# Retention norms of six units: squares summed by two products with minus ones, the root as exponential of a logarithm

**Trace summary.** The page is one execution under the profiler, slowest core; times in us unless marked ns, Lnnn a source line. Parts: engine busy times, 40 slices in busy tenths (PEclk is TensorE's granted clock), DMA queues, the critical chain, the costliest instruction groups (busy, mean ns, idle before and its releaser), DMA issues.

```text
span 1317.2 us, 18039 instructions
## 1 busy us (share of the span) xinstructions
PE 1289.7 (98%) x6874; PEld 1106.0 (84%) x6874; DVE 941.3 (71%) x1415; ACT 580.2 (44%) x889; POOL 357.4 (27%) x262
## 2 busy tenths in 40 slices
PE   5999999999999999999999999999999999999997
PEld 5998888778898888888888878888888988888887
DVE  7765654796777558888678888776785577776663
ACT  1422322321264347666422587653452477734441
POOL 1200210055620004655434221122115322221122
PEclk9999999999999999999999999999999999999999
DMA  9565666537725620111234311213533111212111
GB/s 376 171 199 180 187 201 193 158 117 204 234 79 153 174 87 21 41 52 51 88 122 142 112 65 64 96 53 110 154 97 115 65 64 65 95 55 75 64 64 64
DMA packets 35093, 155.18 MB, mean 118 GB/s; under 512 B 6848, under 2 KB 9024, under 8 KB 23744
## 3 DMA queue, kind: packets, MB, share of 16 engines
q1 hardware_dynamic: 35008, 154.04, 36.9%
HBM read 151.92 MB, written 2.10 MB: 117 GB/s over the span
## 4 chain that ended last, share of the span: by engine, by line
PE 88%; DVE 5%; issue 3%; ACT 1%; POOL 1%; DMA 1%; SPq 0%; DVEq 0%; POOLq 0%; ACTq 0%
PE bank L971 25%; PE bank L973 24%; PE bank L972 24%; PE bank L1334 2%; PE bank L1319 1%; PE bank L1338 1%; PE bank L1179 1%; DVE keep L2477 1%; PE bank L1510 1%; PE bank L1537 1%; PE bank L1535 1%; DMA ada_first<-adat 1%; PE bank L1307 1%; PE bank L1306 1%; PE bank L978 1%
## 5 line engine op out<-in xcount | busy, mean ns | idle before, releaser
L971 PE MATMUL bank<-h_lo,w_hi 128*128 128x512 f32 (+1 forms) x1064 | 407.1, 383 | 0.7 <-DVE k_both L2045 0.5
L973 PE MATMUL bank<-h_hi,w_hi 128*128 128x512 f32 (+1 forms) x1064 | 402.5, 378 | 0.0
L972 PE MATMUL bank<-h_hi,w_lo 128*128 128x512 f32 (+1 forms) x1064 | 402.2, 378 | 0.0
L1883 DVE TENSOR_TENSOR w_lo<-w_raw,w_hi 128x2048 fp32r<-128x2048 f32 (+2 forms) x91 | 207.1, 2275 | 75.6 <-ACT w_hi L1557 75.4
L971 PEld LDWEIGHTS bank<-h_lo,w_hi 128*128 128x128 f32 x1064 | 200.2, 188 | 37.6 <-issue 1.8
L973 PEld LDWEIGHTS bank<-h_hi,w_hi 128*128 128x128 f32 x1064 | 200.1, 188 | 37.7
L972 PEld LDWEIGHTS bank<-h_hi,w_lo 128*128 128x128 f32 x1064 | 200.3, 188 | 36.3 <-issue 0.2
L1557 ACT ACTIVATE w_hi<-w_raw 128x2048 fp32r<-128x2048 f32 (+2 forms) x91 | 166.7, 1832 | 89.7 <-PE bank L973 72.9
L1925 DVE SCALAR_TENSOR_TENSOR acc<-ada_raw,cond_four,acc 128x1024 f32<-128x1024 f32 x62 | 87.5, 1411 | 3.9 <-DMA ada_raw<-adat 1.0
L1685 ACT ACTIVATE tmp<-bank 128x512 f32<-128x512 f32 x48 | 28.8, 600 | 112.3 <-PE bank L973 111.1
L2477 DVE TENSOR_TENSOR_SCAN keep<-keep,rmats 128x127 f32<-128x127 f32 (+2 forms) x64 | 57.8, 942 | 1.0
(11 more groups left out here) (359 smaller groups left out, 2688.1 us busy)
## 6 DMA issues: line engine op xcount, KB each, us to landing
w_raw<-wt SPq DMA_DIRECT2D x83, 1024.0 KB, 5.5
ada_raw<-adat SPq DMA_DIRECT2D x256, 128.0 KB, 2.9
ada_first<-adat SPq DMA_DIRECT2D x16, 512.0 KB, 12.2
ada_raw<-adat SPq DMA_DIRECT2D x32, 256.0 KB, 5.7
w_raw<-wt SPq DMA_DIRECT2D x8, 640.0 KB, 3.9
spare_raw<-wt SPq DMA_DIRECT2D x3, 1024.0 KB, 5.1
x<-xt SPq DMA_DIRECT2D x4, 512.0 KB, 15.5
out<-outf SPq DMA_DIRECT2D x16, 128.0 KB, 1.8
```

Of the source, the lines that this page charges most:

```text
L971: pe.matmul(dst, ah, bl, start=start, stop=False, skip_group_check=True)
L972: pe.matmul(dst, al, bh, start=False, stop=False, skip_group_check=True)
L973: return pe.matmul(dst, ah, bh, start=False, stop=stop, skip_group_check=True)
L1883: dve.tensor_tensor(w_lo[wb[T]][:, 0:n], w_raw[wb[T]][:, 0:n], f(w_hi[wb[T]][:, 0:n]), ALU.subtract).then_inc(w_lo_done, 1)
```

**Timings so far.**

| what | value |
|---|---|
| median of 3 runs | 1319.26 us (1318.76 to 1321.21) |
| the profiled execution's span | 1317.2 us; the time of that execution by itself is not given |
| TensorE busy | 1289.7 us, 98% of the span |
| VectorE, ScalarE, GpSimd busy | 71%, 44%, 27% |
| granted TensorE clock, mean | 0.998 of full speed |
| 903 to 975 us (units 4 to 7 of layer 2) | TensorE 71.41 of 72.00 us, VectorE 54.38, ScalarE 29.80 |
| 975 to 993 us (end of unit 7, layer 2) | TensorE 17.77 of 18.00 us, VectorE 14.20, ScalarE 9.69 |
| consecutive 128x512 products, start to start | 0.22 to 0.23 us (busy 0.39 us each, since they overlap) |
| ScalarE, 128x512 from a bank (L1685) | 600 ns |
| VectorE, 128x512 product or difference (L2540, L2547) | 684 ns |

**Reference program.**

```python
def retention(q, k, v):
    ...
    o = (o_inner + o_cross).reshape(b, h, s, v.shape[-1])
    mu = jnp.mean(o, axis=-1, keepdims=True)
    var = jnp.mean(jnp.square(o - mu), axis=-1, keepdims=True)
    return (o - mu) * lax.rsqrt(var + EPS)

def hybrid_layer(x, c_act, norm_g, w_ada, b_ada, w_in, w_out, pos):
    ...
    y_ret = merge_heads(y_ret) * jax.nn.silu(rg)
    ...
    y = jnp.concatenate([y_ret, y_sb], axis=-1) @ w_out
    return x + gate[:, None, :] * y
```

**Patch.** For units 4, 5 and 6 of each of the two layers (six of eight norms) the squares are split into a high and a low fp32r part, both are multiplied by a 128x128 matrix of minus ones, which gives the negative sum on all partitions of bank 7 at once, and ScalarE takes exp(-0.5 ln(sum/128 + eps)) of all 512 columns into an SBUF tile. The column sums, the root, the reciprocal and the transposes of these units fall away. Unit 7 keeps them.

```diff
@@ plan_steps
-                if sub == 0 and norm:
-                    steps.append(dict(op="stat_bcast", **norm))
-                    steps.append(dict(op="ret_norm", l=l, u=a - 1, s=norm["stat"]))
-                    norm = None
+                if sub == 0 and a > SP_PAIRS:
+                    steps.append(dict(op="ret_sum", l=l, u=a - 1))
+                    steps.append(dict(op="ret_norm", l=l, u=a - 1))
...
             if a >= SP_PAIRS:
-                norm = stat(P, 1, False, "ret2", 7, (7,))
+                steps.append(dict(op="ret_squares", l=l, u=a))
...
         T = begin(late_ada=True, late_low=True)
-        out_part(0, 1, 2, 3)
-        steps.append(dict(op="stat_bcast", **norm))
-        steps.append(dict(op="ret_norm", l=l, u=6, s=norm["stat"]))
+        out_part(0, 1)
+        steps.append(dict(op="ret_sum", l=l, u=6))
+        out_part(2, 3)
+        steps.append(dict(op="ret_norm", l=l, u=6))
@@ TensorE
+                elif op == "ret_sum":
+                    g = 8 * (d["l"] - 2) + d["u"]
+                    pe.wait_ge(rsq_lo_done, SUMMED[d["l"], d["u"]])
+                    pe.wait_ge(mixf_done, g)
+                    minus_ones = rmats[:, 1, :]
+                    pe.matmul(bank[:, 7, :], minus_ones, ret_sq_lo[:], start=True, stop=False, skip_group_check=True)
+                    pe.matmul(bank[:, 7, :], minus_ones, ret_sq_hi[:], start=False, stop=True,
+                              skip_group_check=True).then_inc(rsum_full, 1)
@@ ScalarE
-                        if r >= 1:
+                        if u > SP_PAIRS:
+                            act.wait_ge(rsum_full, SUMMED[l, u - 1])
+                        elif l > 2:
                             act.wait_ge(stc_done, cols_full(RET_STAT[r - 1]))
-                        act.activation(ret_sq[:], bank[:, 5 + r % 2, :], ACT.Square).then_inc(rsq_done, 1)
+                        ins = act.activation(ret_sq[:], bank[:, 5 + r % 2, :], ACT.Square)
+                        if u < 7:
+                            ins = act.activation(ret_sq_hi[:], bank[:, 5 + r % 2, :], ACT.Square)
+                        ins.then_inc(rsq_done, 1)
+                elif op == "ret_sum":
+                    act.wait_ge(rsum_full, SUMMED[d["l"], d["u"]])
+                    act.wait_ge(mixf_done, 8 * (d["l"] - 2) + d["u"])
+                    link(act.activation(ret_sd[:], bank[:, 7, :], ACT.Ln, scale=-1.0 / P, bias=col("eps", 1)))
+                    act.activation(ret_sd[:], ret_sd[:], ACT.Exp, scale=-0.5).then_inc(rsd_done, 1)
@@ VectorE
+                elif op == "ret_squares":
+                    dve.wait_ge(rsq_done, RH * (d["l"] - 2) + d["u"] - SP_PAIRS + 1)
+                    dve.tensor_tensor(ret_sq_lo[:], ret_sq[:], f(ret_sq_hi[:]), ALU.subtract).then_inc(rsq_lo_done, 1)
                 elif op == "ret_norm":
                     k = d["u"] - SP_PAIRS
                     g = 8 * (d["l"] - 2) + d["u"]
-                    dve.wait_ge(stb_done, d["s"] + 1)
+                    dve.wait_ge(ro_full, RH * (d["l"] - 2) + k + 1)
+                    if d["u"] == 7:
+                        dve.wait_ge(stb_done, d["s"] + 1)
                     dve.wait_ge(chunk_taken, taken(AG_CHUNK[g] + 1))
                     dve.wait_ge(mixf_done, g)
                     link(dve.tensor_tensor(mixf[:, k, :], bank[:, 5 + k % 2, :], ag[:, g % 2, :], ALU.mult))
-                    dve.tensor_tensor(mixf[:, k, :], mixf[:, k, :], bank[:, 7, :], ALU.mult).then_inc(mixf_done, 1)
+                    if d["u"] == 7:
+                        factor = bank[:, 7, :]
+                    else:
+                        dve.wait_ge(rsd_done, SUMMED[d["l"], d["u"]])
+                        factor = ret_sd[:]
+                    dve.tensor_tensor(mixf[:, k, :], mixf[:, k, :], factor, ALU.mult).then_inc(mixf_done, 1)
```

More of the change, by code:

```diff
@@ L553, in build @@
         ret_sq = place("ret_sq", [P, S], F32, s_at)
+        ret_sq_lo = place("ret_sq_lo", [P, S], F32R, s_at)
+        ret_sq_hi = place("ret_sq_hi", [P, S], F32R, s_at + 2 * KB)
+        ret_sd = place("ret_sd", [P, S], F32, s_at + 4 * KB)
         o_other = place("o_other", [P, S], F32, s_at + 2 * KB)
@@ L693, in build @@
         rsq_done = sem("rsq_done")
+        rsq_lo_done = sem("rsq_lo_done")
+        rsum_full = sem("rsum_full")
+        rsd_done = sem("rsd_done")
         m_hi_done = sem("m_hi_done")
@@ L817, in build @@
         stats = [d for d in steps if d["op"] == "stat_cols"]
-        RET_INDEX = {d["stat"]: i for i, d in enumerate(d for d in stats if d["lhs"] == "ret2")}
+        RET_INDEX = {d["stat"]: RH * (i + 1) - 1 for i, d in enumerate(d for d in stats if d["lhs"] == "ret2")}
+        SUMMED = {(l, SP_PAIRS + i): (RH - 1) * (l - 2) + i + 1 for l in (2, 3) for i in range(RH - 1)}
         RET_STAT = {i: s for s, i in RET_INDEX.items()}
```

**Effect.** Run time went up by 0.58%.

| | median us | range | runs |
|---|---|---|---|
| before | 1319.01 | 1318.47 to 1321.21 | 4 |
| changed | 1327.25 | 1326.72 to 1327.31 | 4 |

The ratio is 1.0058, 95% interval 1.0043 to 1.0072: slower by 0.6%. The profiled execution took 1327.28 us, with a span of 1325.5 us.

What follows compares the result with a forecast made beforehand. TensorE was taken to bound the kernel where the change acts. Each layer gains 1.6 us in units 4 and 5 and loses 2.3 to 2.8 at its end, 2 us worse over two layers: 1321.0 us, between 1315.0 and 1324.0.

Steps and rivals of the forecast that it cites:

- a layer lose 2.3 to 2.8 us at its end: End of each layer: the loss there, against 1.6 us gained before; 1 us worse a layer, 2 us for two.
- TensorE bounds the kernel, and the new norm saves some 0.8 us in units 4 and 5: Units 4 and 5: two products of 0.45 us replace some 1.2 us on TensorE, saving 1.6 us a layer.
- ScalarE's extra work is hidden in units 4 and 5: Units 4 and 5: the extra Square, logarithm and exponential, 0.6 us each, fall into ScalarE's idle time.
- Unit 6 is different: Unit 6: the logarithm begins behind the weight copy, after 983.87, so the second product moves from 983.59 to 986.4, 2.8 us.
- the length of ScalarE's chain there: Unit 6, after 983.87: one table load of 1.28 us and two operations of 0.6 us, factor at about 986.4.
- TensorE stands still for the transposes of unit 7: End of a layer: later VectorE work and the root's table reload move these transposes from 988.71 to about 991; TensorE waits.
- TensorE's standstill: End of a layer: TensorE idles until unit 7's transposes at about 991; the layer loses 2.3 to 2.8 us there.
- VectorE, 0.35 us longer: Unit 6: VectorE sets when unit 7's values product starts, so the 0.8 us that unit 6 saves is lost.

**Why the prediction was right in its place and wrong in its size.**

The prediction was 1321.0 us, between 1315.0 and 1324.0, some 2 us slower than before. It was 1327.25 us, 8.2 us slower. It had a layer lose 2.3 to 2.8 us at its end; the two forms of unit 6's norm differ by 11.8 us in two layers, 5.9 us a layer.

The main cause of the measured outcome: for unit 6, the last norm but one of each layer, ScalarE has to do table load, logarithm, table load, exponential in the few microseconds before TensorE needs unit 7's squares. TensorE stands still for 3.2 us in each layer, and its clock then drops to half. With the norm of unit 6 put back alone, the kernel took 1315.4 us instead of 1327.3, against 1319.3 before. With a plain scaling in place of logarithm and exponential, so that the factor is wrong but no table is loaded for it, it took 1317.6 us.

- **TensorE bounds the kernel, and the new norm saves some 0.8 us in units 4 and 5.** Right. The new norm in those units alone saved 3.86 us in four norms, 0.96 us each. The products with minus ones are cheap: 0.24 us apart, like their neighbours.
- **ScalarE's extra work is hidden in units 4 and 5.** Right, and there even two table loads are hidden. From 903 to 975 us TensorE is busy for 71.40 us of 72, where it was 71.41, while ScalarE's busy time went from 29.80 to 37.24 us.
- **Unit 6 is different, because its logarithm stands behind the weight copy, and TensorE will stand still for unit 7.** Right as to the place; this is where the loss is. The step that failed is the length of ScalarE's chain there, "a table load of 1.28 us, and then two operations of 0.6 us". The trace has two loads of 1.28 us, one ahead of the logarithm and one ahead of the exponential, and operations of 0.69 and 0.63 us. From the start of the weight copy to the product with the factor it is 5.95 us, where the prediction's numbers give 4.4. With the second load gone, the wait of TensorE went from 3.2 to 2.0 us and the kernel took 1323.0 us, which is inside the range that was given, 1315 to 1324.
- **TensorE stands still for the transposes of unit 7, which come late by way of VectorE.** The wait was another. The transposes carry none; TensorE waits one step earlier, before unit 7's column sums, for ScalarE's squares, and these stand in ScalarE's order behind the high part of unit 6, which needs the late product. From that product's start to the column sums it is 1.95 us (986.14 to 988.09).
- **TensorE's standstill was counted as its length and nothing more.** The slow clock is the second term that was missing. After the standstill the granted clock was 0.50 for 6.8 us in layer 2 and for 3.4 us in layer 3, where it was 1.00 before. With the gap filled by 13 products that nobody reads the clock stayed at 1.00 and the kernel was 4.3 us faster, 1323.0 us.
- **VectorE, 0.35 us longer, takes away what unit 6 saves, since it sets when the values product of unit 7 starts.** Right in what it costs, wrong in how. In layer 2 it is 10.02 us before and 10.04 us now from the value transposes of unit 7 to that values product (972.99 to 983.01, 971.39 to 981.43), so the saving is lost. But the values product no longer waits. The subtraction for the low squares (0.67 us, at 977.38) stands in VectorE's order behind six splits of mixed channels, and TensorE waits 1.0 us for it in each layer, before the two products with minus ones. The squares had been ready since 967.2 us; no run moved the subtraction forward.

The sum, from the timelines: six norms at 0.96 us, with unit 6 taken to save as much as units 4 and 5, give 5.8 us. Against it stand the gaps between where TensorE's next instruction would have begun and where it did, 1.17 and 3.35 us in layer 2 (976.94 to 978.11, 984.74 to 988.09) and 1.16 and 3.40 us in layer 3, 9.1 us in all, and the slow clock, 4.6 us by the spans of the profiles with and without the filling products (1325.5 and 1320.9). That is 7.9 us of the 8.2 measured. The slow clock is the least certain term: the medians give 4.3 us, and half of the 10.2 us spent at half clock is 5.1 us.

The two causes are tied: the shorter the chain, the shorter the standstill, and with 0.5 us of it the clock did not fall at all. So the two table loads of unit 6, 2.56 us a layer or 5.1 us in both, cost 9.7 us.

The Trainium skill, "ScalarE: Activation LUTs", section "Table sets: the hidden batching unit", says that a logarithm followed by an exponential takes one table load, since one set has both. The trace here does not agree: it shows 12 loads for the six pairs, and the measurement decides. The same page of the Trainium skill, section "What ACT_TABLE_LOAD costs", gives 1283 ns for the load and 2.66 us with a drain. The first agrees (1283 ns in all twelve), the second does not: from the end of the logarithm at 984.10 to the start of the exponential at 985.41 it is 1.31 us.

**What to carry to other kernels.**

A cheaper form of a step that is repeated is worth what it saves only where its chain is hidden; at the end of a stage, where the next step waits for it, count the whole chain on every engine it crosses, and where it holds a logarithm and an exponential, count a table load for each until a trace shows otherwise. Here the new form in four of the six places gave 3.9 us, and in all six it lost 8.2. When a TensorE that hardly stood still begins to wait, look at the granted clock behind the wait: here that cost 4.3 us on top of 9.1 us of gaps, about half as much again.

**What the runs showed of the hardware.**

- A standstill of TensorE of 3.2 us was followed by the lower clock level, 0.50, for 6.8 us in layer 2 and for 3.4 us in layer 3; one of 2.0 us by 3.4 and 3.2 us of it; and waits of 1.0 and 0.5 us by none. So equal standstills can be followed by slow stretches of unequal length. The busy share doesn't show it: TensorE is busy for 2.00 of 2.00 us at half clock, and its 512-column products start 0.43 us apart instead of 0.23.
- The clock did not fall during the standstill but after TensorE had begun again, by 0.5 us in layer 2 (988.09 to 988.6) and by 1.4 us in layer 3 (1273.91 to 1275.3).
- Extra products in the gap, about 3 us of work, made the kernel faster by 4.3 us. The Trainium skill, "TensorE: Matmul & The Clock Gate", section "Part 1: The HAM clock gate (the "warmup" mystery)", says that the throttled state is the default and that activity lifts it; the trace agrees, with 0.50 behind the gap and 1.00 behind the filled one.
- A logarithm and an exponential in turn took a table load of 1.28 us each, though they were next to each other on ScalarE. A scaling with bias and a copy in their place took none.
